# Bias products hoisted, projections interleaved, an earlier Sin, and a new schedule of the weight ring in a one-core MoE block

## The diff under test

- Ring: the first three pairs are written out and go round five slots as before; from unit 18 on only four slots are used, in the order 3, 0, 1, 2. A loop of six passes with two pairs follows, and the last pair stands apart. Only the first time are units 5, 6, 7 and 10 loaded in pieces, unit 5 in five pieces with two halves of the old first quarter ahead, the first of them allowed after the first half of the first k.
- The bias products of pair p + 1 stand behind the scatter products of pair p; those of pair 0 stand in the router, while its mask is made. The one-hot matrices are made ahead of the router.
- Router: the positions are taken and the first selection is made ahead of the gates' normalization, straight from the positions.
- Front: projection 0 and a quarter of projection 1 stand between U's products 5, 6 and 7; the rest of projection 1 follows them. Sin stands ahead of the third group of x's scaling, and its table is loaded first.

```diff
-TURN = 5
-LOOPS = 3
-CUTS = {5: 4, 6: 2, 7: 2, 10: 2}
+TURN = 2
+FIRST = 3
+LOOPS = 6
+CUTS = {5: (0, 1, 2, 4, 6, 8), 6: (0, 4, 8), 7: (0, 4, 8), 10: (0, 4, 8)}
+        def place(n):
+            return n % RING if n < FIRST_UNITS else (3, 0, 1, 2)[(n - FIRST_UNITS) % 4]
         def slot(n):
-            return at(ring, (n % RING) * UNIT, UNIT)
+            return at(ring, place(n) * UNIT, UNIT)
...
+            def stream(r, t, n):
+                sync.wait_ge(s.unit_used, credit(r, t, n))
+                sync.dma_start(slot(n), source(t, n)).then_inc(landed[place(n)], 16)
...
-            A(ff_sd, epsc, ACT.Square)
+            A(ff_sd, epsc, ACT.Sin)
             for m, (k0, k1) in enumerate(k_split):
+                if m == 2:
+                    act.wait_ge(s.angle, 1)
+                    A(trig_sc, trig_sc, ACT.Sin).then_inc(s.trig, 1)
...
-            act.wait_ge(s.angle, 1)
-            A(trig_sc, trig_sc, ACT.Sin).then_inc(s.trig, 1)
             A(ff_b, epsc, ACT.Sqrt)
...
+            dve.wait_ge(s.pos_full, 1)
+            STT(out=posm, in0=ps[:, 6, 0:64]..., in1=msk3, ...).then_inc(s.sc_added, 1)
+            dve.wait_ge(s.sc_added, 1)
+            TT(sel[:, :, :, :], number_, spread(posm[:, :, 0:2]), ALU.is_equal).then_inc(s.sel_ready, 1)
             dve.wait_ge(s.exped, 1)
             link(TT(ex, ex, msk, ALU.mult))
...
             for k in range(NK):
+                elif k == 5:
+                    pe.wait_ge(s.ss_moved, 1)
+                    mm(ps[:, 7, 0:TOK], ones, ss_quarter, ...).then_inc(s.ss_x, 1)
+                    project(0, 0, 4)
+                elif k == 6:
+                    project(0, 4, 8)
+                elif k == 7:
+                    project(1, 0, 2)
...
-            project(0)
+            project(1, 2, 8)
...
+            def gate_up_bias(r, t, p):
+                for h in range(2):
+                    for g in range(4):
+                        mm(ps[64 * h:64 * h + 64, 2 + g, :], onehot[32 * g:32 * g + 32, h, :],
+                           bias[32 * g:32 * g + 32, :], start=True, stop=False, ...)
...
+                    if (p, e, k, b) == (0, 0, 0, 0):
+                        last.then_inc(s.first_used, 1)
...
+                if not last_pair:
+                    gate_up_bias(r, t, p + 1)
             def all_pairs(r):
+                for p in range(FIRST):
+                    experts(r, 0, p)
                 with pe.Fori(0, LOOPS) as t:
-                    for p in range(TURN):
+                    for p in range(FIRST, FIRST + TURN):
                         experts(r, t, p)
-                experts(r, LOOPS, 0, True)
+                experts(r, LOOPS, FIRST, True)
```

More of the change, by code:

```diff
@@ L53 @@
 FRONT_LOADS = 11
-FRONT_UNITS = 5
+FRONT_UNITS = 1
 PAIR_UNITS = 6
-TURN = 5
-LOOPS = 3
-LAST = TURN * LOOPS
-ROUND_UNITS = 100
-CUTS = {5: 4, 6: 2, 7: 2, 10: 2}
-EARLY = 6
+TURN = 2
+FIRST = 3
+LOOPS = 6
+UNITS = PAIRS * PAIR_UNITS
+FIRST_UNITS = FIRST * PAIR_UNITS
+CUTS = {5: (0, 1, 2, 4, 6, 8), 6: (0, 4, 8), 7: (0, 4, 8), 10: (0, 4, 8)}
+EARLY = 7
 PIECES = {3: ((0, 1), (1, 2), (2, 3), (3, 4)), 4: ((0, 4), (4, 6), (6, 8)), 5: ((0, 2), (2, 4), (4, 6), (6, 7), (7, 8))}
@@ L389, in linker, with landings @@
             return link
+        def place(n):
+            return n % RING if n < FIRST_UNITS else (3, 0, 1, 2)[(n - FIRST_UNITS) % 4]
+        def landings(n):
+            return len(CUTS.get(n, (0, 1))) - 1
+        round_landings = [sum(landings(m) for m in range(UNITS) if place(m) == q) for q in range(RING)]
         def slot(n):
-            return at(ring, (n % RING) * UNIT, UNIT)
+            return at(ring, place(n) * UNIT, UNIT)
         def last_piece(u, i):
@@ L408, in base_units, with credit @@
         def base_units(r, t):
-            return r * ROUND_UNITS + t * (TURN * PAIR_UNITS)
-        def early(r, t):
-            return r * (LOOPS * EARLY) + t * EARLY
+            return r * UNITS + t * (TURN * PAIR_UNITS)
+        def credit(r, t, n):
+            earlier = [m for m in range(n) if place(m) == place(n)]
+            return r * UNITS + FRONT_UNITS if not earlier else base_units(r, t) + (FRONT_UNITS + earlier[-1] + 1)
         def number(r, t, p):
@@ L447, in _ @@
                 sync.dma_start(r3(wts(n), k), src).then_inc(loaded[n], 16)
[L449 to L455, removed]
-                    else:
[L457 to L483, removed]
@@ L485, in all_pairs, with source @@
-            def all_pairs(r):
-                with sync.Fori(0, LOOPS) as t:
-                    for p in range(TURN):
-                        stream(r, t, p)
-                stream(r, LOOPS, 0, True)
-            all_pairs(0)
+            def source(t, n):
+                e, u = n // PAIR_UNITS, n % PAIR_UNITS
+                if u < 4:
+                    src = w_gu[bass.ds(t * (4 * TURN) + (4 * e + u), 1), :, :]
+                else:
+                    src = w_dn[bass.ds(t * (2 * TURN) + (2 * e + u - 4), 1), :, :]
+                return src.rearrange("e p f -> p (e f)")
@@ new lines, in stream, with cut_unit @@
+            def stream(r, t, n):
+                sync.wait_ge(s.unit_used, credit(r, t, n))
+                sync.dma_start(slot(n), source(t, n)).then_inc(landed[place(n)], 16)
+            def cut_unit(r, n):
+                cuts, w = CUTS[n], UNIT // 8
+                for i in range(len(cuts) - 1):
+                    if i == len(cuts) - 2:
+                        sync.wait_ge(s.unit_used, credit(r, 0, n))
+                    else:
+                        sync.wait_ge(s.first_used, r * EARLY + ({5: 0, 6: 4, 7: 5, 10: 6}[n] + i + 1))
+                    o = slice(w * cuts[i], w * cuts[i + 1])
+                    sync.dma_start(slot(n)[:, o], source(0, n)[:, o]).then_inc(landed[place(n)], 16)
@@ new lines, in last_unit, with all_units @@
+            def last_unit(r, n):
+                sync.wait_ge(s.unit_used, credit(r, 0, n))
+                u = n % PAIR_UNITS
+                w = UNIT // (4 if u == 3 else 8)
+                for j, (k0, k1) in enumerate(PIECES[u]):
+                    sync.dma_start(slot(n)[:, w * k0:w * k1], source(0, n)[:, w * k0:w * k1]).then_inc(
+                        last_piece(u, j) or landed[place(n)], 16)
+            def all_units(r):
+                for n in range(RING, FIRST_UNITS + 4):
+                    if n in CUTS:
+                        cut_unit(r, n)
+                    else:
+                        stream(r, 0, n)
+                with sync.Fori(0, LOOPS - 1) as t:
+                    for n in range(FIRST_UNITS + 4, FIRST_UNITS + 4 + TURN * PAIR_UNITS):
+                        stream(r, t, n)
+                for n in range(FIRST_UNITS + 4 + TURN * PAIR_UNITS * (LOOPS - 1), UNITS):
+                    if n < UNITS - len(PIECES):
+                        stream(r, 0, n)
+                    else:
+                        last_unit(r, n)
@@ L492, in _ @@
+            sync.wait_ge(s.front_used, 3)
+            stream(0, 0, 0)
+            sync.wait_ge(s.yt_full, 2)
+            stream(0, 0, 1)
+            sync.wait_ge(s.xo_full, 8)
+            stream(0, 0, 2)
+            sync.wait_ge(s.front_used, 6)
+            stream(0, 0, 3)
+            sync.wait_ge(s.front_used, 7)
+            stream(0, 0, 4)
+            all_units(0)
             sync.wait_ge(s.flag_ready, 1)
@@ L495, in _ @@
                 with sync.Fori(1, ROUNDS) as r:
[L496 to L499, removed]
+                    for n in range(RING):
+                        stream(r, 0, n)
+                    all_units(r)
             for sig, n, i, h in ((s.fin_dve, 1, 0, 0), (s.fin_act, 1, 0, 1), (s.fin_dve, 2, 1, 1)):
@@ L998, in _, with pick_bias @@
             TT(sq_cp[:, :, 0], sq_cp[:, :, 0], sq_cp[:, :, 1], ALU.add).then_inc(s.sq_added, 1)
+            def pick_bias(t, p):
+                picks = diag32.rearrange("p (h t) -> p h t", h=2)[:, :, bass.ds(t * TURN + p, 1)]
+                v.tensor_copy(onehot, picks.to_broadcast([P, 2, SLOTS])).then_inc(s.hot_ready, 1)
+            v.tensor_copy(sel16, diag32[:, 16:17].to_broadcast([P, P])).then_inc(s.sel16_ready, 1)
+            pick_bias(0, 0)
             acc3, xn3 = r3(acc[:, :], NT), r3(xn[:, :], NT)
@@ L1070, in _ @@
                            in1=at(col, V_RB, NE), op0=ALU.mult, op1=ALU.add)
-                if i == 0:
-                    last.then_inc(s.y_free, 2)
-            link(last)
+                last.then_inc((s.y_free, s.gu_free)[i], 2)
+            dve.wait_ge(s.gu_free, 2)
             for i in range(NT):
@@ L1079, in wide @@
                 return a.to_broadcast([P, NT, NE])
-            TT(sh3, lg3, wide(v83[:, :, 0:1]), ALU.subtract).then_inc(s.shifted, 1)
             TT(gt3, lg3, wide(v83[:, :, 3:4]), ALU.is_gt)
@@ L1090, in _, with spread @@
             TT(msk3, gt3, eq3, ALU.add).then_inc(s.mask_ready, 1)
+            TT(sh3, lg3, wide(v83[:, :, 0:1]), ALU.subtract).then_inc(s.shifted, 1)
             dve.wait_ge(s.mask_ready, 1)
```

(114 more changed lines are left out.)

## What the kernel has to compute

```python
hn = rmsnorm(x, norm_mix[l]); proj = hn @ w_in[l]
u, p, bg, cg, hv = jnp.split(proj, splits, axis=-1)
y_ssm = s5_mixer(u, ...)     # needs cos and sin of li * step, powers of a, a scan, GELU, GLU
y_pool = pool_mixer(p, ...); y_conv = short_conv_mixer(bg, cg, hv, ...)
x = x + mixed @ w_out[l]
h = rmsnorm(x, norm_ffn[l])
logits = h @ router_w + router_b; top_vals, top_idx = lax.top_k(logits, 4)
gates = softmax(top_vals)
# per expert e, for its tokens:
gu = xb @ w_gu[e] + b_gu[e]                      # 1024 x 2048
act = gate * sigmoid(1.702 * gate) * (up + 1.0)  # both clipped
y = act @ w_dn[e] + b_dn[e]                      # 1024 x 1024
out = rmsnorm(x + sum of gate * y, final_norm)
```

## The kernel as it stood

| | |
|---|---|
| median of 3 runs | 1044.3 us (1044.3 to 1045.51) |
| the profiled execution | 1042.68 us, span 1040.5 us |
| TensorE busy, its granted clock | 972.3 us (93%), 0.992 |
| VectorE, ScalarE, GpSimd busy | 276.2, 122.3, 50.7 us |
| moved by DMA | 421.82 MB, of it 417.60 MB in the queue of the weights |
| GB/s in the first eight of 40 slices of 26 us | 358 202 168 425 323 398 429 435 |
| GB/s in most later slices | 429 to 435 |
| GB/s in slices 17 and 28 | 418, 419 |

### One profiled run, no edit

How to read it: one execution, slowest core, us unless ns; L and a number is a source line. 1 busy time by engine, 2 the same in 40 slices (tenths; PEclk the granted TensorE clock), 3 DMA queues, 4 the chain that set the end, 5 groups by cost and what they waited for, 6 DMA issues and landing times.

```text
span 1040.5 us, 13041 instructions
## 1 busy us (share of the span) xinstructions
PE 972.3 (93%) x5478; PEld 401.9 (39%) x5478; DVE 276.2 (27%) x589; ACT 122.3 (12%) x215; POOL 50.7 (5%) x38
## 2 busy tenths in 40 slices
PE   7999999999999998999989999889989999898996
PEld 6876534343434342333424333323424333332432
DVE  6884413131222221212222122212212122212222
ACT  4335300000000000101000000001000000001003
POOL 1960000000000000000000000000000000000000
PEclk9999999999999998999999999999999999999999
DMA  9549799999999999999999999999999999999993
GB/s 358 202 168 425 323 398 429 435 429 430 434 429 434 430 429 432 418 433 433 429 431 433 428 433 431 429 433 419 431 434 430 428 434 430 429 433 430 429 418 154
DMA packets 24572, 421.82 MB, mean 405 GB/s; under 512 B 2816, under 2 KB 2944, under 8 KB 8896
## 3 DMA queue, kind: packets, MB, share of 16 engines
q1 hardware_dynamic: 22928, 417.60, 94.2%
q10 hardware_dynamic: 1280, 1.77, 0.6%
q0 software_dynamic: 304, 1.57, 0.4%
HBM read 418.70 MB, written 1.05 MB: 403 GB/s over the span
## 4 chain that ended last, share of the span: by engine, by line
PE 58%; DMA 35%; DVE 4%; issue 1%; ACT 1%; SPq 0%; DVEq 0%; ACTq 0%
DMA ring<-w_dn 27%; PE ps L1490 21%; PE ps L1509 20%; DMA ring<-w_gu 8%; PE ps L1475 5%; PE ps L1583 2%; PE ps L1247 2%; PE ps L1259 2%; PE ps L1503 1%; PE ps L1526 1%; PE ps L1550 1%; DMA xn<-x_t 1%; PE ps L1392 1%; DVE ring L927 1%; DVE ring L925 1%
## 5 line engine op out<-in xcount | busy, mean ns | idle before, releaser
L1490 PE MATMUL ps<-ring,arena 128*64 128x512 f32 x2048 | 454.0, 599 | 19.0 <-DMA ring<-w_gu 19.0
L1490 PEld LDWEIGHTS ps<-ring,arena 128*64 128x64 f32 x2048 | 143.6, 138 | 308.1 <-issue 285.3
L1509 PE MATMUL ps<-ring,arena 128*64 128x512 f32 x1024 | 230.1, 597 | 11.0 <-DMA ring<-w_dn 11.0
L1135 DVE TENSOR_SCALAR arena<-ps 128x512 f32<-128x512 f32 x32 | 22.1, 692 | 455.6 <-PE ps L1490 455.6
L1509 PEld LDWEIGHTS ps<-ring,arena 128*64 128x64 f32 x1024 | 70.0, 137 | 147.7 <-issue 134.5
L1132 DVE COPY arena<-ps 64x512 f32<-64x512 f32 x32 | 22.2, 694 | 194.2 <-PE ps L1509 194.2
L1583 PE MATMUL ps<-arena 128*128 128x512 f32 x128 | 59.1, 605 | 13.9 <-DVE arena L1132 13.9
L1475 PEld LDWEIGHTS ps<-arena,xn 128*128 128x128 f32 x512 | 58.4, 192 | 13.4 <-issue 13.4
L1475 PE MATMUL ps<-arena,xn 128*128 128x128 f32 x512 | 61.4, 278 | 0.9 <-DVE arena L1171 0.9
L1155 DVE TENSOR_TENSOR acc<-ps,acc 128x512 f32<-128x512 f32 x64 | 44.3, 692 | 28.5 <-PE ps L1583 28.4
L585 POOL TENSOR_TENSOR xn<-acc,arena 128x512 f32<-128x512 f32 x2 | 2.5, 1270 | 938.8 <-DVE acc L1155 938.8
(11 more groups left out here) (258 smaller groups left out, 465.7 us busy)
## 6 DMA issues: line engine op xcount, KB each, us to landing
ring<-w_gu SPq DMA_DIRECT2D x57, 4096.0 KB, 39.4
ring<-w_dn SPq DMA_DIRECT2D x24, 4096.0 KB, 36.5
ring<-w_gu SPq DMA_DIRECT2D x12, 2048.0 KB, 29.8
ring<-w_dn SPq DMA_DIRECT2D x17, 1024.0 KB, 28.7
ring<-w_dn SPq DMA_DIRECT2D x7, 2048.0 KB, 33.8
ring<-w_in SPq DMA_DIRECT2D x5, 1024.0 KB, 16.2
ring<-w_out SPq DMA_DIRECT2D x4, 1024.0 KB, 16.7
ring<-w_gu SPq DMA_DIRECT2D x4, 1024.0 KB, 36.6
```

What stands on the lines that cost most here:

```text
L1135: TS(gsb, ps[:, 2 + 2 * i, :], LIMIT, None, ALU.min).then_inc(s.g_ready, 1)
L1490: last = mm(ps[64 * h:64 * h + 64, 2 + 2 * e + b, :], xtg[:, k, 64 * e:64 * e + 64], r3(slot(n), 4)[:, k % 4, FE * b + 512 * h:FE * b + 51 ...
L1509: last = mm(ps[64 * h:64 * h + 64, Y_BANK[e], :], act_t[e][:, (kf % 4) * P + (kf // 4) * 64:(kf % 4) * P + (kf // 4) * 64 + 64], r3(slot(n ...
```

## Measured

Faster: a run takes 0.92% less time than it did.

The changed kernel takes 1034.45 us (median of 4 runs, 1033.42 to 1035.16) against 1044.3 us before (1043.18 to 1045.51). The ratio is 0.9908, 95% interval 0.9895 to 0.992, that is 9.6 us less (9.85 by the medians). The profiled executions, from which all rows here are read, lie closer together: 1042.68 us before and 1034.69 after, spans 1040.5 and 1032.4. I had forecast 1040.3 us, with a range down to 1036.0: the direction was right, the size was not.

The account below looks back on a forecast made before the run. The weights' stream was taken to set the end, about 58.2 us a pair against TensorE's 54.05. Gains of 5.0 and 1.0 us less 2 us for four slots gave net 4 us: 1040.3 us, range 1036.0 to 1045.0.

Parts of the forecast that it names:

- Earlier first use: Start of the weights' use: the end moves with TensorE's first use of them; front, router, bias products and first piece sum to 5.0 us.
- the front: Ahead of the router: Sin loses its table load and the third group ahead of it, about 2.6 us; counted as 1.8 us.
- the router: From mask to gather: 2.9 us should become 1.6, with positions then selection alone, a gain of 1.3 us.
- the bias products: Ahead of the first gate-up: they leave the path, a gain of 1.04 us.
- w_in's landing: In the front: projections between U's products may wait for their weights; on the strongest opposite way, late landing eats the front's gain.
- The first piece allowed half a k earlier: Weights' stream at the first pair: the first piece is allowed after half a k, 0.87 us earlier, counted as gain.
- Four slots: Ring from unit 18 on: slots for units 19 to 22 come free 0 to 3 us late, a loss of 2 us.
- Units no longer loaded in pieces in later passes: Loop's later passes: repeated loads in pieces cost about 0.7 us in each of two weak slices; 1.0 us gain.
- Back edges: Loop: two become five, each costing TensorE about 5.5 us; hidden by the ring, 113.6 us against 116.4 of the stream.
- wait for weights from the seventh pair on: Loop behind the front: TensorE, 54.05 us a pair against the stream's 58.2, waits for weights from the seventh pair on.
- my 4: Whole kernel: forecast net gain of 4 us, from gains of 5.0 and 1.0 us against a loss of 2 us.

## Review

### Why the prediction was wrong

**The main cause.** The kernel became 9.6 us faster, 8.1 between the profiled executions, for two reasons of about equal weight. The first gate-up, TensorE's first use of the experts' weights, starts 4.45 us earlier (127.38 to 122.93 us), and the weights' stream behind it lost 5.09 us less; the end took 1.44 us more. Most of the second reason is code loading. The weights come in units of 4 MB, one every 9.71 us. A loop body of five pairs of experts is loaded again in every pass, at 2.4 packets of 16 KB a pair, over the same DMA engines as the weights, and every eighth packet made one unit 1.4 to 1.7 us late. A body of two pairs is loaded once: between 380 and 970 us there were 24 such packets before and none after. With four pairs in the body and nothing else altered the 24 packets were back and the kernel took 1039.21 us, 4.8 more; with six pairs 1038.63 us, 4.2 more.

**Earlier first use: right.** I summed 1.8 us from the front, 1.3 from the router and 1.04 from the bias products, 4.1 us; measured 4.45. Front: TensorE's last block of six projections starts at 45.68 instead of 47.42 us, 1.74 us. Sin came over 5 us earlier (13.83 to 8.71), but most of that did not reach TensorE: the path now goes through w_in's landing at 26.85 us and TensorE's own work, as I had allowed for. Router: mask to gather 2.92 to 1.57 us, 1.35. Bias products: 1.04, and putting them back brought back exactly that interval (3.74 to 4.78 us); the time rose by 1.2 us with overlapping intervals, and the profiled execution had the same span, so their price at the end is not shown. Some 0.3 us more lies between the projections and the mask, where 1.74 us of lead became 2.06; its cause is not shown. The lead carried over: units 6 to 13 of the weights landed 4.2 to 4.3 us earlier.

**The first piece allowed half a k earlier, 0.87 us: no gain.** The first piece of unit 5, the first to be loaded once TensorE has begun on the weights, did land 4.5 us after the first gate-up's start, where the larger one took 6.8. But the first half of unit 6 must wait for the use of half of unit 1, and it landed 21.9 us after the start, against 21.6 before. The step failed because the next piece had another limit than the first.

**Four slots, a loss of 2 us: it did not come.** I had the slots for units 19 to 22 come free 0 to 3 us after the stream wants them. They were free in time: the loads of units 19 to 23 were issued 7.3, 8.2, 7.1, 4.1 and 7.0 us before the unit ahead of each had landed, and units 18 to 23 landed 9.70 to 9.72 us apart. The term put the stream too near to TensorE: unit 7 was complete only 36.5 us after the first gate-up's start. Four slots cost nothing here.

**Units no longer loaded in pieces in later passes, 1 us: right.** With pieces put back six times the kernel took 2.7 us more, 0.46 each; the two repetitions of the kernel before are 0.9 us.

**Back edges, 5.5 us of TensorE each, hidden by the ring: this step failed.** I took the idle time of 3.68 us at the first back edge before as a price of any back edge, and as one that TensorE alone pays. It is the price of a body that is loaded again. With two pairs in the body TensorE goes over the back edge without idle time; with four it stood 5.95 and 5.55 us, with six 5.29. That idle was hidden, as I said: one back edge or two made no difference that can be measured. What the forecast put at nothing is what the same loading costs the stream; the instruction queue is only 0.3% of the DMA engines' time on the page before. Four late units before, 6.1 us in sum, against two of 0.7 and 1.0 us in the first passes after, are 4.4 us, and this put the time outside the range. I also had TensorE wait for weights from the seventh pair on; the first such wait before was in the eighth, at 526.70 us.

**That the rest of the sum fits is luck.** Without the 4.4 us the profiled difference is 3.7, near my 4. But four other steps missed: a loss of 2 us that did not come, a gain of 0.87 that did not come, 0.3 us more from the earlier first use, and 1.44 us lost at the end. They cancel each other.

The Trainium skill, "Runtime: NRT & Kernel Launch", section "Instruction fetch mechanics", gives TensorE 128 KiB for instructions, refilled in blocks of 16 KiB, and says that a taken branch to a target outside the current window of two blocks stalls. At the measured 2.4 blocks a pair, an estimate from that page is 77 KiB for two pairs, which fits into 128, and 154 KiB for four, which doesn't. The traces agree with the 128 KiB and with the stall, and not with a window of two blocks: two pairs are nearly five blocks, and their back edges showed no load and no idle time. The page also says that prefetch is purely sequential and that the cost of crossing a block is mostly hidden; here the loop of two pairs ran without any load, and the loads that did come cost the stream 1.5 us for each eight. The measurements decide.

**The end, not foreseen: a loss.** From the last scatter products to the end took 13.23 us instead of 11.79. VectorE stood 3.23 us ahead of the final reciprocal, "issue", that is for nothing that the profile shows; before it stood 0.64 us behind ScalarE. The timeline of VectorE, after and then before:

```profile
1026.91 0.16 DVE L1235 RECIPROCAL arena<-arena 128x1 f32<-128x1 f32 x1 [3.23 <-issue]
```

```profile
1033.87 0.16 DVE L1196 RECIPROCAL arena<-arena 128x1 f32<-128x1 f32 x1 [0.64 <-ACT arena L780]
```

The same gap, 2.95 to 2.98 us, stands in all four variants of the changed kernel, so it is no accident of one run. In all five traces two 8 KB packets of the other instruction queue (14) begin inside the gap, the first 1.0 to 1.1 us after VectorE's last instruction ahead of it began (1024.57 and 1025.51 us in the changed kernel); before, the first one began at 1034.27, when this reciprocal had already run. This agrees with a late load of VectorE's own instructions. The trace does not name the engine of a packet and no run moved the load, so the cause stays open. The final reciprocal comes 2.58 us later behind the last scatter products than before, and 1.1 us of that is made good behind it.

### What to carry to other kernels

Where a stream of weights sets the end, look at the instruction queue too, not at its share but at its packets: if they go on through the loop, the body is too long to be held, and a shorter body takes them away (24 packets and 4 to 5 us here). When you estimate whether a shallower ring opens gaps, take from the trace when each load is issued and when the unit ahead of it lands; here the loads stood 4 to 8 us ahead. And price a back edge by the body that it jumps over: it was 3.1 to 6 us of TensorE with four, five or six pairs and nothing with two.

### What the runs showed of the hardware

- A 16 KB instruction packet occupied a DMA engine for about 1.0 to 1.1 us. With five pairs in the body, and with four between 380 and 970 us, only each eighth delayed a unit of the stream, by 1.4 to 1.7 us; with six pairs two of each eight did, by 1.1 and 0.4 to 0.5 us. The count is not strict: with four pairs a unit was 1.7 us late already at 307.0 us, with five packets between it and the next late one.
- The packets hold up one half of the stream. Each unit signals its landing in sixteen parts. In the kernel before these came within 2.3 us of each other up to the unit that landed at 338.7 us, and within 3.7, 5.3, 7.0 and 8.4 us at the four late units. At the last of these eight parts lay within 2.1 us and the other eight 6.0 to 8.4 us ahead of the last part. So eight of the sixteen fell behind, by about 1.5 us for each eight packets, and the unit counts as landed with the slowest of them. In the changed kernel the spread stayed at 3.3 to 3.4 us from 380 to 970 us. That each packet holds up one DMA engine, and the next packet the next one, would explain this; the trace does not name the engine of a packet, so it stays an inference.
- TensorE's loop of two pairs, 116.56 us a pass, ran from 380 to 970 us without one instruction packet.
- After the idle time at the first back edge before, the granted clock was 0.50 between 400 and 405 us and 0.94 in the next 5 us, and the bias products took 2.01 us instead of 1.11 and the gate-up behind them 15.58 us instead of 13.95. That none of it reached the end is argued: TensorE's next wait for weights came behind it, at 526.70 us. The view of stretches (us, then busy time of each engine, granted clock, DMA share, GB/s) of the kernel before:

```profile
395.00:400.00 5.00, 1.64 (x4) 0.38 (x2) 2.04 (x3) 0.00 (x0) 0.00 (x0) 0.87 0.99 423
400.00:405.00 5.00, 4.68 (x24) 1.23 (x26) 0.00 (x0) 0.00 (x0) 0.00 (x0) 0.50 1.02 436
405.00:410.00 5.00, 5.00 (x26) 1.56 (x24) 0.00 (x0) 0.00 (x0) 0.00 (x0) 0.94 1.00 433
```

TensorE was busy for 1.64 of the 5 us before the clock fell to 1.2 GHz (0.50), and the DMA went on at 423 to 436 GB/s throughout.
